# Modulation vectors beside the feed-forward weights: products on TensorE, or multiply-adds on VectorE

### What does this kernel compute?

```python
D_MODEL = 1024; SEQ = 512; CTX_LEN = 256; N_MOD = 6; D_FF = 4 * D_MODEL

def modulate(h, shift, scale):
    return h * (1 + scale) + shift

def squared_relu_mlp(h, w1, w2):
    return jnp.square(jax.nn.relu(h @ w1)) @ w2

# in every layer i, for the latent (c) and the context class (c_ctx)
mod_l = jnp.split((jax.nn.silu(c) @ w_mod[i] + b_mod[i])[:, None, :], N_MOD, axis=-1)
mod_c = jnp.split((jax.nn.silu(c_ctx) @ w_mod[i] + b_mod[i])[None, None, :], N_MOD, axis=-1)
x = x + mod_l[5] * squared_relu_mlp(modulate(rms_norm(x, norm2_g[i]), mod_l[3], mod_l[4]), ...)
```

### What does the change do?

VectorE now forms the modulation products. For each chunk and class it multiplies feature tile 0 of `mod_wide` by a per-partition scalar of `cT`, then multiplies and adds tiles 1 to 7 into an accumulator of 128 x 768 (`K.mod_acc`, one per class): 2 + 14 instructions per chunk. The eight of tiles 0 to 3 stand at the start of VectorE's chunk, ahead of the low part of the down weights; the eight of tiles 4 to 7 stand behind the second low part and ahead of the first `gate_out`. TensorE turns each accumulator (6 transposes of 128 x 128 per class) in output half 1, after tile 0 and after tile 2, and VectorE sums the 128 columns of each turned block. ScalarE's copy of the rows is gone. The slab is loaded in two halves.

```diff
-                load_mod(sp, 0)
+                for half in range(2):
+                    load_mod(sp, 0, half, again=False)
...
-                    if load_mod and part == 0:
-                        load_mod(sp, c)
+                    if load_mod:
+                        load_mod(sp, c, part)
...
+    def load_mod(sp, c, half, again=True):
+        if again:
+            sp.wait_ge(K.mod_product.h, 2 * KD * c + (mp0 + KD * (half - 1)))
+        k0 = half * SLAB_K
+        sp.dma_start(K.mod_wide[:, k0:k0 + SLAB_K, :], mod.w[:, k0:k0 + SLAB_K, ds(c * MOD_W, MOD_W)]).then_inc(K.mod_loaded[half].h, 16)
+
+    def modulation_products(dve, c, half):
+        dve.wait_ge(K.mod_loaded[half].h, 16 * c + (ml0[half] + 16))
+        if half == 0:
+            dve.wait_ge(K.mod_turned.h, 2 * c + mt0)
+        for k in range(half * SLAB_K, (half + 1) * SLAB_K):
+            for cls in range(2):
+                acc, col = K.mod_acc[:, cls, :], K.cT[:, mod.layer // 2, k, cls:cls + 1]
+                if k == 0:
+                    ins = dve.tensor_scalar(acc, K.mod_wide[:, k, :], col, None, ALU.mult)
+                else:
+                    dve.wait_ge(K.mod_product.h, 2 * KD * c + (mp0 + 2 * (k - 1) + cls + 1))
+                    ins = dve.scalar_tensor_tensor(acc, K.mod_wide[:, k, :], col, acc, ALU.mult, ALU.add)
+                ins.then_inc(K.mod_product.h, 1)
+
+    def modulation_sums(dve, c, cls):
+        dve.wait_ge(K.mod_turned.h, 2 * c + (mt0 + cls + 1))
+        dve.tensor_reduce(K.mod_sum[:, 0:MOD_W // P, cls:cls + 1].rearrange("p b x -> p (b x)"), mod_psum.rearrange("p (b j) -> p b j", j=P),
+                          AX.X, ALU.add).then_inc(K.mod_summed.h, 1)
...
-                if mod:
-                    act.wait_ge(K.mod_used.h, mu0 + c + 1)
-                    act.activation(K.mod_row_wide[:, :], mod_psum, ACT.Copy).then_inc(K.row_out.h, 1)
...
+                if mod:
+                    modulation_products(dve, c, 0)
                 split_lo(K, dve, g + 1, 0)
                 for j in range(nt):
                     parts(c, j)
                 split_lo(K, dve, g + 1, 1)
+                if mod:
+                    modulation_products(dve, c, 1)
                 for h in range(2):
                     for j, t in enumerate(tiles):
                         tile_done(dve, c, 1 + h, j)
                         gate_out(K, dve, sc0 + 2 * nt * c + h * nt + j, h, t, K.bank[j], j)
...
+                        if mod and h == 1 and j in (0, 2):
+                            modulation_sums(dve, c, j // 2)
...
-            def modulation_rows(c):
-                pe.wait_ge(K.mod_loaded[0].h, 16 * c + (ml0 + 16))
-                pe.wait_ge(K.mod_added.h, ma0 + c)
-                mod_rows(K, pe, mod_psum[:, 0:SLAB_N], mod.layer, K.mod_wide[:, :, 0:SLAB_N])
-                mod_rows(K, pe, mod_psum[:, SLAB_N:MOD_W], mod.layer, K.mod_wide[:, :, SLAB_N:MOD_W]).then_inc(K.mod_used.h, 1)
-
-            def modulation_columns(c):
-                pe.wait_ge(K.row_out.h, mo0 + c + 1)
-                mod_turns(K, pe, mod_psum, K.mod_row_wide[:, :], MOD_W // P).then_inc(K.mod_turned.h, 1)
+            def modulation_columns(c, cls):
+                pe.wait_ge(K.mod_product.h, 2 * KD * c + (mp0 + 2 * KD - 1 + cls))
+                pe.wait_ge(K.mod_summed.h, 2 * c + (ms0 + cls))
+                mod_turns(K, pe, mod_psum, K.mod_acc[:, cls, :], MOD_W // P).then_inc(K.mod_turned.h, 1)
...
-                    if mod and j == 2:
-                        modulation_rows(c)
...
-                    if mod and j == 2:
-                        modulation_columns(c)
+                    if mod and j in (0, 2):
+                        modulation_columns(c, j // 2)
```

More of the change, by code:

```diff
@@ L579, in mlp_stage @@
     chunks = D_FF // FF_CHUNK
-    mu0, mo0, mt0, ma0, ml0 = K.mod_used.n, K.row_out.n, K.mod_turned.n, K.mod_added.n, K.mod_loaded[0].n
+    mt0, ms0, mp0, ml0 = K.mod_turned.n, K.mod_summed.n, K.mod_product.n, [K.mod_loaded[half].n for half in range(2)]
     MOD_W = 6 * D // chunks
@@ L584, in mlp_stage @@
     mod_psum = K.psum[:, 6:8, :].rearrange("p a b -> p (a b)")[:, 0:MOD_W]
-    def load_mod(sp, c):
-        sp.wait_ge(K.mod_used.h, mu0 + c)
-        sp.dma_start(K.mod_wide[:, :, :], mod.w[:, :, ds(c * MOD_W, MOD_W)]).then_inc(K.mod_loaded[0].h, 16)
+    def load_mod(sp, c, half, again=True):
[20 more added lines that the diff above has]
+                          AX.X, ALU.add).then_inc(K.mod_summed.h, 1)
     def tile_done(eng, c, which, j):
@@ L651, in body @@
                             norm.beside(K, dve, j)
+                        if mod and h == 1 and j in (0, 2):
+                            modulation_sums(dve, c, j // 2)
                     if ahead and not (last and h):
                         split_lo(K, dve, g + 2, h)
[L654 to L658, removed]
+                    if mod and h == 1:
+                        dve.wait_ge(K.mod_summed.h, 2 * c + (ms0 + 2))
+                        mod_add(K, dve, mod.layer, c * (MOD_W // P), MOD_W // P).then_inc(K.mod_added.h, 1)
             dve.wait_ge(K.gate_done.h, K.gate_done.n)
+            if mod:
+                dve.wait_ge(K.feat_lo.h, K.feat_lo.n)
             ahead_loop(dve, st, body, hold)
@@ L758, in mlp_stage @@
     if mod:
-        for s in (K.mod_used, K.row_out, K.mod_turned, K.mod_summed, K.mod_added):
-            s.n += chunks
-        K.mod_loaded[0].n += 16 * chunks
+        K.mod_added.n += chunks
+        K.mod_product.n += 2 * KD * chunks
+        for s in (K.mod_turned, K.mod_summed):
+            s.n += 2 * chunks
+        for s in K.mod_loaded[0:2]:
+            s.n += 16 * chunks
 def operand_stage(K, src, k_tiles, ctx, dst_hi, dst_lo, scale=None, bias=None, norm=None, affine=None, feat=None, gate=None, gate_scale=1.0,
@@ L2759, in program @@
         K.mod_wide = c.put("mod_wide", [P, KD, 6 * P])
-        K.mod_row_wide = c.put("mod_row_wide", [P, 6 * P])
+        K.mod_acc = c.put("mod_acc", [P, 2, 6 * P])
         K.lam_in = place("lam_in", [P, 4, HEAD_DIM], H + 16 * 1024)
@@ L2915, in program @@
         K.mod_used = sem("mod_used")
+        K.mod_product = sem("mod_product")
         K.row_out = sem("row_out")
```

### What did one profiled run look like?

One profiled execution on the slowest core, in us unless ns is written; L12 is line 12 of the kernel. 1 busy time (PEld: TensorE's weight loads), 2 busy tenths in 40 slices (PEclk: granted clock), 3 DMA queues, 4 the chain that ended last, 5 costly groups with the idle time before them and its releaser, 6 DMA issues. The chain is left out here.

```text
span 3972.0 us, 54790 instructions
## 1 busy us (share of the span) xinstructions
PE 3737.6 (94%) x20683; PEld 3010.6 (76%) x20683; DVE 1973.2 (50%) x2905; ACT 1355.1 (34%) x2365; POOL 808.0 (20%) x604
## 2 busy tenths in 40 slices
PE   6998899999999899999999999999999988889998
PEld 4775688888878677777776688888878865577886
DVE  5736643333353464443446663333356637746445
ACT  3346532121243454222335522121233324433222
POOL 1500012212122111222220012222110018701222
PEclk9999999999999999999999999999999999989999
DMA  5134223223221312444310023233211240022222
GB/s 178 64 117 128 64 85 117 95 96 116 95 66 64 85 44 73 161 148 158 109 55 1 12 88 119 95 105 117 85 64 54 68 137 14 19 96 95 95 95 74
DMA packets 191734, 352.34 MB, mean 89 GB/s; under 512 B 41980, under 2 KB 43597, under 8 KB 191565
## 3 DMA queue, kind: packets, MB, share of 16 engines
q1 hardware_dynamic: 183789, 333.48, 25.6%
q10 hardware_dynamic: 7792, 16.78, 1.1%
HBM read 341.71 MB, written 16.92 MB: 90 GB/s over the span
## 5 line engine op out<-in xcount | busy, mean ns | idle before, releaser
L568 POOL TENSOR_TENSOR x<-x,scaled_buf 128x512 f32<-128x512 f32 (+1 forms) x360 | 465.5, 1298 | 2275.2 <-DVE scaled_buf L560 2274.6
L129 DVE TENSOR_TENSOR w_lo<-raw,w_hi 128x2048 fp32r<-128x2048 f32 x198 | 459.2, 2319 | 807.1 <-ACT w_hi L123 796.1
L123 ACT ACTIVATE w_hi<-raw 128x2048 fp32r<-128x2048 f32 x197 | 377.0, 1914 | 1199.1 <-PE psum L385 1196.6
L383 PE MATMUL psum<-hT_hi,w_hi 128*128 128x256 f32 (+1 forms) x1920 | 678.0, 353 | 2.7 <-DVE hT_lo L787 1.8
L384 PE MATMUL psum<-hT_lo,w_hi 128*128 128x256 f32 (+1 forms) x1920 | 674.8, 351 | 0.0
L385 PE MATMUL psum<-hT_hi,w_lo 128*128 128x256 f32 (+1 forms) x1920 | 674.4, 351 | 0.0
L383 PE MATMUL psum<-w_hi,uT_hi 128*128 128x512 f32 x1280 | 503.8, 394 | 0.0
L385 PE MATMUL psum<-w_hi,uT_lo 128*128 128x512 f32 x1280 | 499.1, 390 | 0.0
L384 PE MATMUL psum<-w_lo,uT_hi 128*128 128x512 f32 x1280 | 498.8, 390 | 0.0
L560 DVE TENSOR_TENSOR scaled_buf<-psum,gate 128x512 f32<-128x512 f32 x360 | 245.3, 689 | 504.3 <-PE psum L385 499.1
L383 PE MATMUL psum<-w_hi,hT_hi 128*128 128x512 f32 x1072 | 420.7, 392 | 9.3 <-ACT qkv L1230 5.9
(11 more groups left out here) (277 smaller groups left out, 4764.6 us busy)
## 6 DMA issues: line engine op xcount, KB each, us to landing
mod_wide<-in_w_mod SPq DMA_DIRECT2D x24, 3072.0 KB, 10.5
raw<-in_w_mlp SPq DMA_DIRECT2D x64, 1024.0 KB, 5.2
raw<-in_ff_w SPq DMA_DIRECT2D x64, 1024.0 KB, 5.2
raw<-in_ssm_w_in SPq DMA_DIRECT2D x20, 1024.0 KB, 5.1
mod_slab<-in_w_mod SPq DMA_DIRECT2D x8, 2048.0 KB, 8.1
raw<-in_b_w_qkv SPq DMA_DIRECT2D x12, 1024.0 KB, 5.1
raw<-in_a_w_qkv SPq DMA_DIRECT2D x11, 1024.0 KB, 5.2
mod_first<-in_w_mod ACTq DMA_DIRECT2D x4, 2048.0 KB, 16.8
```

The lines of the kernel that those rows point to most:

```text
L123: act.activation(K.w_hi[h][:, :, :], K.raw[h][:, :, :], ACT.Copy).then_inc(K.hi_done.h, 1)
L129: dve.tensor_tensor(K.w_lo[h][:, :, :], K.raw[h][:, :, :], K.w_hi[h][:, :, :].bitcast(F32), ALU.subtract).then_inc(K.lo_done.h, 1)
L383: pe.matmul(out, hi_a, hi_w, start=first, stop=False, **check)
L568: pool.tensor_tensor(x, x, K.scaled_buf[:, j % 2, :], ALU.add).then_inc(K.added.h, 1)
```

### How fast was the old version?

| what | number |
|---|---|
| median of three runs | 3974.7 us |
| the profiled execution | 3973.86 us, span 3972.0 us, mean granted clock 0.979 |
| TensorE busy | 3737.6 us, 94% of the span |
| VectorE / ScalarE / GpSimd busy | 50% / 34% / 20% |
| window 790 to 900 us (six tiles) | TensorE 110.00 us busy of 110.00, VectorE 38.91, granted clock 1.00 |
| `mod_wide` loads | 24 of 3,072 KB, 10.5 us from issue to landing |
| `raw` (weight) loads | 1,024 KB each, 5.2 us to landing |
| four-tile stage, first chunk | `mod_wide` load issued at 1577.35 us right behind a weight load; VectorE's last feature part starts at 1579.69 (0.69 us), its next low part of weights (L129) at 1583.13, its first part of the squares (L635) at 1585.47 and its last (L637) at 1593.90 |

### What was predicted before the run?

The prediction took TensorE, busy without a gap in the feed-forward stages, as the bound if VectorE keeps up. From 3974.7 us it took 35 (six tiles), added 6 (four tiles) and 5 (first four-tile chunk): 3951 us, range 3939 to 3964.

### Faster or slower?

New time over old: 0.9955, so close to no change.

The changed kernel takes 3959.2 us, the median of five runs (3952.7 to 3960.2), against 3975.4 us before (five runs, 3974.5 to 3976.4). The ratio is 0.9955, with a 95% interval of 0.9941 to 0.9968: 16 us faster.

A forecast was written before the change was run, and what follows sets the result against it.

The forecast's parts named there:

- the price of a wait of TensorE: Four-tile chunks: TensorE waits about 3 us for the gate multiply, so each of 8 chunks loses 0.8 us, 6 us.
- Six tiles: Six-tile chunks: 2.8 us of products go, 0.65 us of turns come, no wait; 16 chunks give 35 us.
- Four tiles: Four-tile chunks: gate multiply ends at 1700.4 us, TensorE ready at 1697.3; about 3 us wait, 0.8 us lost each.
- The first four-tile chunk: Half slab lands near 1586 us, low part and first squares parts come near 1597, wanted near 1592: 5 us more lost.
- The way to a slower kernel: Accumulating multiplies take 1.4 us, not 1.0; six-tile chunks wait too, four-tile over 6 us: near 3995 us; slower 0.05.
- the 24 us forecast: Whole kernel: 3974.7 us less 35 with six tiles, plus 6 with four tiles and 5 in the first four-tile chunk: 3951.

### Why was the prediction right, and 8 us low?

The forecast was 3951 us with a range of 3939 to 3964; the measured 3959.2 us lies in it, and the direction was right. One term was sized wrong: the price of a wait of TensorE was taken to be the wait alone. The miss of 8 us is not all that term, though. The same kernel measured again took 3952.9 us (median of four), 2 us above the forecast, so the scatter between sets of runs is as large as the gap. The terms below are read inside the profiles, where they are surer.

**The main cause of the outcome.** Two sums of opposite sign. TensorE sheds its modulation products in the two six-tile stages, where nothing else changes its pace: with the change in these stages alone the kernel took 3939.8 us against 3975.5 before, 35.7 us less. In the four-tile stage the change gives back 13 us of that by the times (3952.9 us for the changed kernel beside it), 18 us by the parts added up below, because eight VectorE multiply-adds stand ahead of the gate multiply for which TensorE waits: with the same work put behind the first two gate multiplies of that stage, and TensorE's turns one tile later, the kernel took 3934.4 us.

**Six tiles: 35 us expected, 35.7 measured.** A chunk was to lose 2.8 us of products and gain 0.65 us of turns. From one block of turns to the same block of the next chunk, the first of these stages went from 69.58 us (630.06 to 699.64) to 67.33 us (623.32 to 690.65), which is 2.25 us; the two blocks that end these chunks, before and after:

```profile
699.64 0.82 PE L886 MATMUL psum<-ident,mod_row_wide 128*128 128x128 f32 x6
690.65 0.82 PE L909 MATMUL psum<-ident,mod_acc 128*128 128x128 f32 x6
```

The eight products moved the gate multiply to 684.61 us; TensorE finished its output half 0 about 3 us later and never waited.

**Four tiles: a wait of 3 us expected, 2.7 measured.** TensorE waited 2.64 to 2.73 us in the seven steady chunks and 1.27 us in the first (20.3 us in all). A steady chunk without more than that takes 47.9 us, against 47.14 before: a loss of 0.8 us, as forecast. The idle time of the profile is a little less than what a wait costs: around one of 2.72 us the products start 3.12 us apart (1787.21 to 1790.33 us), and the next 0.33 us later, where 0.23 us is the rule for both, so it adds 3.0 us.

**What the price of the wait left out.** In the chunks of five of seven such waits in one profile, and of four of seven in a second profile of the same kernel, TensorE ran for about 3 us at its lower level of 1.2 GHz, beginning with the wait's end or up to 1.5 us behind it; its products then start 0.43 us apart and not 0.23. These chunks take 49.4 us, 1.5 us more: 7.6 us in the first profile and 6.1 us in the second. With two of the eight multiply-adds moved behind the gate multiplies the wait is 0.87 us, and behind none of seven did the clock fall; with all eight moved it stayed at 1.00 as well. Why it falls behind some waits of 2.72 us and not behind others of the same length is open. The Trainium skill, page "TensorE: Matmul & The Clock Gate", section "What's actually happening", says that a gate passes only a part of the clock's pulses depending on how busy TensorE has been. The traces agree in that the lower level came only in chunks with the longer idle time, 2.7 us, and in none with 0.9 us or less.

**The first four-tile chunk: 5.8 us expected, 5.4 measured, in part by luck.** This chunk was to lose 5 us beyond the 0.8 us of every four-tile chunk. The slab's first half was to land late and delay the parts of the squares. VectorE and TensorE in the kernel after, start of that stage:

```profile
1570.05 1.15 DVE L603 TENSOR_SCALAR mod_acc<-mod_wide,cT 128x768 f32<-128x768 f32 x2 [5.80 <-DMA mod_wide<-in_w_mod]
1571.12 5.66 DVE L606 SCALAR_TENSOR_TENSOR mod_acc<-mod_wide,cT,mod_acc 128x768 f32<-128x768 f32 x6
1576.70 2.28 DVE L129 TENSOR_TENSOR w_lo<-raw,w_hi 128x2048 fp32r<-128x2048 f32 x1
1578.90 0.42 DVE L656 CAST uT_hi<-sq 128x512 fp32r<-128x512 f32 x1
1579.35 0.69 DVE L658 TENSOR_TENSOR uT_lo<-sq,uT_hi 128x512 fp32r<-128x512 f32 x1
```

```profile
1580.19 0.71 PE L384 MATMUL psum<-w_hi,uT_hi 128*128 128x512 f32 x1 [4.29 <-DVE uT_lo L658]
1580.69 0.63 PE L385 MATMUL psum<-w_lo,uT_hi 128*128 128x512 f32 x1
```

VectorE idles 5.80 us for the load, makes its products in 6.7 us, and only then the parts that TensorE needs; TensorE idles 4.29 us. From VectorE's split of the held weight half to the chunk's last turns it is now 1603.17 - 1558.53 = 44.64 us, before 1613.83 - 1574.62 = 39.21. The load and the wait for the parts came about as forecast, but the wait for the gate multiply was 1.27 us in this chunk and not 3, and the lower clock, which the forecast did not have, made up for it: eight products from 1580.19 us on take 1.5 us more than at 0.23 us each. The order of this chunk's first half was not changed in a run.

**The way to a slower kernel did not come.** It needed 1.4 us per accumulating multiply. Eight of them, with the two accumulators taken in turn, took 7.52 us, 0.94 us each.

The sum of the parts: 36 us saved with six tiles (16 chunks of 2.25 us); 12.9 us lost in the seven steady four-tile chunks (342.88 against 329.96 us) and 5.4 us in the first. That leaves 17.7 us, against 16.2 us between the medians and 14.6 us between the two profiled spans; the rest lies within the scatter of the stretches that the change does not touch. Of the 24 us forecast it misses 6, and the lower clock in the steady chunks is 7.6.

### What carries over to other kernels?

Work given to an engine that is half idle is free only where it stands behind what the busy engine waits for next: here eight instructions per chunk cost 18.5 us more of the kernel's time ahead of two short gate multiplies than behind them (3952.9 against 3934.4 us), where a smaller wait of 0.3 us per chunk was left. Check the slack in the shortest variant of a stage: the eight instructions were hidden with six tiles and made TensorE wait with four, since TensorE's work on output half 0 shrinks with the tiles while the added work does not. And price a wait of TensorE at more than its length when it is as long as 2.7 us: in these traces it brought another 1.5 us through half-speed products in 9 of 14 cases, and none in 7 cases of 0.9 us.

### What did the runs show of the hardware?

- Nearly the same wait, 2.64 to 2.73 us in seven chunks, is followed by half speed in some chunks and not in others, within one execution: chunks of 47.9 and of 49.4 us stand side by side.
- VectorE and GpSimd take longer side by side. Eight multiply-adds took 7.52 us with GpSimd idle and 9.22 us beside two of its additions; two of them beside two additions took 3.64 us, where 0.94 us each would be 1.9. So two additions cost VectorE 1.7 us in both cases, however many multiply-adds stood there. In the seven steady four-tile chunks a GpSimd addition took 1289 ns before the change and 1632 ns with the products behind the gate multiplies. The Trainium skill, page "SBUF — State Buffer", section "SBUF: two separate sides", says that a VectorE instruction with two inputs in SBUF and a GpSimd instruction that reads SBUF take a shared pair of ports in turns. The durations here agree in direction: the multiply-adds grew by 1.7 us beside two additions that took 3.26 us together. That the ports are the cause was not tested.
